# A hybrid attention and state-space layer on eight cores: weight loads placed earlier, pair outputs written ahead of their reads, row sums in two banks

## The edit

The loads of the first three gate and output weights are issued ahead of the third quarter's write, and the others up to the ninth after that quarter's reads; ScalarE casts the first six ahead of the last quarter's first GELU, and the tenth after the last. ScalarE's turn of the third quarter comes one pair earlier. Of the last quarter's pairs, the next pair's write is issued ahead of the read of the one before, with two semaphores (`g_out`, `g_outb`) in turn. The load of ScalarE's sigmoid table moves ahead of the last turn. The row sums alternate between PSUM banks 2 and 4. The list of semaphores at the end of stage C is shorter, and the state-space parameters share a semaphore with the constants.

```diff
@@ -51,10 +51,10 @@
 
 SEMS = """sig gsum consts consts2 bub_in warm memo w_in0 w_in1 w_in2 w_in3 w_in4 w_in5 w_vec w_pool x_in0 x_in1 x_in2 sq ln rstd hn hn_tp hnT u_acc u_out
 z_tp z_act z_vec z_edge acc rope_in0 rope_in1 rope_a rope_b rope_add v_out v_tiles
-ssm_in prep_v prep_a lb_b lb_a lb_x lb_tp lb pw_keep
+prep_v prep_a lb_b lb_a lb_x lb_tp lb pw_keep
 score mx neg expo esk esk_exp den rden pT pt0 pt1 pv att att_sq att_ln att_rstd att_hn att_tp att_mix
 cl_in cl_b cl_a cl ly2 kt kt_out t_zero t_put
-arg ang sin absv cos decay coef bu_pre pre swap state st_copy bu rot_v rot_sum scan rot y_acc y_out gelu g_out y_in y_in0 y_in1 y_in2 y_in3 y_bf y_bf1
+arg ang sin absv cos decay coef bu_pre pre swap state st_copy bu rot_v rot_sum scan rot y_acc y_out gelu g_out g_outb y_in y_in0 y_in1 y_in2 y_in3 y_bf y_bf1
 wg_in0 wg_in1 wg_in2 g2_in w_glu w_out glu gate gated gsq gss gms gcol gstd grs mix_s xr_in0 xr_in1 xr_in2 xr_in3 proj res res_sq
 res_std res_rstd res_hn res_tp hn2T hs_out0 hs_out1 hs_out2 hs_out3
 wu_in wu up evac tap silu act_out wd_in wd
@@ -63,8 +63,7 @@
         "prep_v prep_a lb_b lb_a lb_x lb_tp lb pw_keep score mx neg expo esk esk_exp den rden pT pt0 pt1 pv att att_sq "
         "att_ln att_rstd att_hn att_tp att_mix").split()
 PH_P = "cl_b cl_a cl ly2 kt kt_out t_zero t_put".split()
-PH_C = ("arg ang sin absv cos decay coef bu_pre pre swap state st_copy bu rot_v rot_sum scan rot y_acc y_out gelu "
-        "g_out y_in y_in0 y_in1 y_in2 y_in3 y_bf y_bf1 w_glu w_out sig").split()
+PH_C = "y_acc gelu w_out warm y_bf y_bf1 g_out g_outb".split()
 PH_D = ("glu gate gated gsq gsum gss gms gcol gstd grs mix_s proj res res_sq res_std "
         "res_rstd res_hn res_tp hn2T hs_out0 hs_out1 hs_out2 hs_out3").split()
 PH_E = "wu up evac tap silu act_out wd".split()
@@ -712,9 +711,9 @@
 
             c, m = divmod(p, 2)
             e.wait_ge(*at("gsum", p))
-            if m == 0 and c > 0:
-                e.wait_ge(*at("gms", c - 1))
-            e.matmul(ps[2][0:1, 0:8 * GC[c][1]], ones, sq2[2 * p % 4][:, 0:8 * GC[c][1]], start=(m == 0), stop=(m == 1)).then_inc(*up("gss", p))
+            if m == 0 and c > 1:
+                e.wait_ge(*at("gms", c - 2))
+            e.matmul(ps[2 + 2 * (c % 2)][0:1, 0:8 * GC[c][1]], ones, sq2[2 * p % 4][:, 0:8 * GC[c][1]], start=(m == 0), stop=(m == 1)).then_inc(*up("gss", p))
         e.wait_ge(*at("gated", "ones"))
         for k in range(24):
             if k < 20:
@@ -837,7 +836,6 @@
                 e.wait_ge(*at("z_tp", n))
                 e.activation(z_place(n), psb[4 + tp_at["z_act", n] % 2].rearrange("p (g b) -> p g b", g=8), AF.Copy).then_inc(*up("z_act", n))
             if step == "step" and n == "dt":
-                e.wait_ge(*end("ssm_in"))
                 e.wait_ge(*end("consts2"))
                 e.activation(pr["dt"], pr["dt"], AF.Exp).then_inc(*up("prep_a", "dt"))
             if step == "step" and n == "trig":
@@ -911,20 +909,21 @@
             if k < 3:
                 tables(k + 1)
             if k == 3:
-                for i in range(3):
+                for i in range(6):
                     gate_weights(i)
             for q in range(4 * k, 4 * k + 4):
                 e.wait_ge(*at("y_out", (q, 1)))
                 yy = yq(2 * q, 2)
                 e.activation(yy, yy, AF.Gelu_apprx_tanh).then_inc(*up("gelu", q))
-                if k > 0 and q % 4 == 1:
+                if k > 0 and q % 4 == (0 if k == 3 else 1):
                     by_tokens(e, k - 1)
                 if q >= 12:
-                    for i in ((3, 4, 5), (6, 7), (8,), (9,))[q - 12]:
+                    for i in ((), (6, 7), (8,), ())[q - 12]:
                         gate_weights(i)
+
+        e.activation(gs[0][:, 0:2], scalars, AF.Sigmoid).then_inc(*up("sig", "table"))
+        gate_weights(9)
         half_by_tokens()
-
-        e.activation(gs[0][:, 0:2], scalars, AF.Sigmoid).then_inc(*up("sig", "table"))
         for s in PH_C:
             e.wait_ge(*end(s))
 
@@ -1354,7 +1353,7 @@
         def sums(c):
             j0, nb = GC[c]
             e.wait_ge(*at("gss", 2 * c + 1))
-            e.tensor_copy(srow[0:1, 8 * j0:8 * (j0 + nb)], ps[2][0:1, 0:8 * nb]).then_inc(*up("gms", c))
+            e.tensor_copy(srow[0:1, 8 * j0:8 * (j0 + nb)], ps[2 + 2 * (c % 2)][0:1, 0:8 * nb]).then_inc(*up("gms", c))
         for k in range(20):
             gated(k)
             if k % 4 == 3 and k > 4:
@@ -1528,7 +1527,7 @@
                 wload(t - 1)
             if t == 9:
                 for dst, src in SSM_IN:
-                    e.dma_start(out=dst, in_=src).then_inc(*up("ssm_in", "all", 16))
+                    e.dma_start(out=dst, in_=src).then_inc(*up("consts2", "all", 16))
             xload(t)
         for s in PH_A:
             e.wait_ge(*end(s))
@@ -1550,22 +1549,36 @@
 
         gs_v = gs_d.rearrange("(t c) g n -> c g t n", t=8)
         for k in range(3):
+            if k == 2:
+                e.wait_ge(*at("rot", (11, 1)))
+                for i in range(3):
+                    gate_weights(i)
             e.wait_ge(*at("gelu", 4 * k + 3))
             e.dma_start(out=gs_d[:, 8 * k:8 * k + 8, :], in_=yq(8 * k, 8)).then_inc(*up("g_out", k, 16))
             e.wait_ge(*at("g_out", k))
             for g in range(8):
                 e.dma_start(out=yrow[k][16 * g:16 * g + 16].rearrange("p (t n) -> p t n", t=8), in_=gs_v[:, 8 * k + g]).then_inc(*up("y_in", k, 16))
-        e.wait_ge(*at("rot", (11, 1)))
-        for i in range(6):
+        for i in range(3, 9):
             gate_weights(i)
-        for q in range(12, 16):
+
+
+        def pair_out(q):
             e.wait_ge(*at("gelu", q))
-            e.dma_start(out=gs_d[:, 2 * q:2 * q + 2, :], in_=yq(2 * q, 2)).then_inc(*up("g_out", q, 16))
-            e.wait_ge(*at("g_out", q))
+            e.dma_start(out=gs_d[:, 2 * q:2 * q + 2, :], in_=yq(2 * q, 2)).then_inc(*up("g_outb" if q % 2 else "g_out", q, 16))
+
+        def pair_in(q):
+            e.wait_ge(*at("g_outb" if q % 2 else "g_out", q))
             for g in (2 * q, 2 * q + 1):
                 e.dma_start(out=z3[16 * (g - 24):16 * (g - 24) + 16].rearrange("p (t n) -> p t n", t=8), in_=gs_v[:, g]).then_inc(*up(f"y_in{q - 12}", q, 16))
-            for i in ((6, 7, 8), (9,), (), ())[q - 12]:
-                gate_weights(i)
+        pair_out(12)
+        pair_out(13)
+        pair_in(12)
+        pair_out(14)
+        pair_in(13)
+        pair_out(15)
+        gate_weights(9)
+        pair_in(14)
+        pair_in(15)
         e.dma_start(out=wus0.rearrange("p c n -> p (c n)"), in_=wup_d[0]).then_inc(*up("wu_in", 0, 16))
         e.wait_ge(*at("w_out", 8))
         e.dma_start(out=g2, in_=g2_d).then_inc(*up("g2_in", "all", 16))
```

## The computation

```python
def layer(h):                                   # one layer, D_MODEL 1024, SEQ 8192, BATCH 2
    hn = rms_norm(h, ln1_g)
    q, k, v, u = split(hn @ w_in + b_in)
    attn = sliding_window_gqa(rotary(q), rotary(k), v, sinks)      # window 128, 8 heads
    y = gelu(s5_ssm(u))                         # 32 groups of 16 channels, 64 complex states
    ssm = y * sigmoid(y @ w_glu + b_glu)        # 512 x 512
    mix = concat([rms_norm(attn, g_attn), rms_norm(ssm, g_ssm)])
    h = h + mix @ w_out                         # 1024 x 1024
    h = h + conv_ffn(rms_norm(h, ln2_g))        # up-projection, conv(3), SwiGLU, down-projection
    return rms_norm(h, lnf_g)
```

## Where the time went without the edit

| | |
|---|---|
| time, median of 3 runs | 1244.76 us (1243.15 to 1244.86) |
| profiled execution, its own time | 1241.38 us |
| its span on the slowest core | 1239.9 us (the cores: 1232.6 to 1239.9) |
| busy: TensorE / VectorE / ScalarE / GpSimd | 973.2 / 879.3 / 668.2 / 343.6 us |
| mean granted TensorE clock of that core | 0.892 of full speed |
| 612 to 624 us: busy TensorE / VectorE / ScalarE / GpSimd, granted clock | 4.35 / 10.34 / 9.26 / 0.00 us, 0.50 |
| 624 to 645 us | 0.00 / 2.19 / 8.05 / 0.00 us, 0.50 |
| 645 to 686 us | 27.55 / 23.68 / 20.90 / 30.69 us, 0.87 |
| 686 to 698 us | 11.78 / 1.42 / 1.69 / 0.00 us, 0.56 |
| 698 to 770 us | 66.02 / 65.75 / 37.90 / 0.00 us, 1.00 |

### Its profile

How to read it: one execution, slowest core, us unless ns; L and a number is a source line. 1 busy time by engine, 2 the same in 40 slices (tenths; PEclk the granted TensorE clock), 3 DMA queues, 4 the chain that set the end, 5 groups by cost and what they waited for, 6 DMA issues and landing times.

```text
span 1239.9 us, 20456 instructions; the slowest of 8 cores (1232.6 to 1239.9 us)
## 1 busy us (share of the span) xinstructions
PE 973.2 (78%) x5918; PEld 518.8 (42%) x5984; DVE 879.3 (71%) x1427; ACT 668.2 (54%) x1319; POOL 343.6 (28%) x261
## 2 busy tenths in 40 slices
PE   3799999768687633334226998999999999999997
PEld 1355454344344421122112444555555555544443
DVE  3566788889978568999826498788888888722232
ACT  4786443567778653656245255666666666611111
POOL 0523444434310010000008100465555555500000
PEclk9899999879889965556559799999999999999999
DMA  8954222211112103321770165422232223223222
GB/s 236 297 184 137 86 86 86 68 35 52 52 35 69 52 18 54 68 52 17 188 219 3 68 238 188 153 102 104 105 143 111 103 103 130 81 102 114 103 102 102
DMA packets 46413, 131.63 MB, mean 106 GB/s; under 512 B 13832, under 2 KB 18312, under 8 KB 43088
## 3 DMA queue, kind: packets, MB, share of 16 engines
q1 hardware_dynamic: 45568, 127.96, 31.9%
q0 software_dynamic: 736, 2.36, 0.6%
HBM read 107.67 MB, written 20.99 MB: 104 GB/s over the span
## 4 chain that ended last, share of the span: by engine, by line
PE 60%; DVE 17%; issue 11%; ACT 6%; DMA 4%; DVEq 1%; SPq 1%; POOL 0%; ACTq 0%; POOLq 0%
PE psum L760 25%; PE psum L786 12%; PE psum L568 6%; PE psum L535 6%; PE psum L735 3%; DMA xt<-xw 2%; DVE mx L1070 2%; ACT pbf L821 1%; ACT hnb L800 1%; DMA gs<-Zp 1%; ACT hnT L814 1%; PE psum L524 1%; DVE xr L1376 1%; DVE wv L1307 1%; PE psum L707 1%
## 5 line engine op out<-in xcount | busy, mean ns | idle before, releaser
L760 PE MATMUL psum<-hn2T,wub 128*128 128x412 bf16 (+1 forms) x1760 | 308.2, 338 | 1.3 <-ACT hn2T L969 1.3
L760 PEld LDWEIGHTS psum<-hn2T,wub 128*128 128x128 bf16 x1760 | 172.1, 98 | 136.8 <-issue 3.3
L1402 DVE SCALAR_TENSOR_TENSOR accv<-psum,cw_s,accv 128x410 f32<-128x410 f32 (+1 forms) x220 | 140.8, 640 | 52.6 <-ACT accv L987 51.7
L786 PE MATMUL psum<-wdb,actT 128*128 128x512 bf16 x689 | 151.2, 379 | 0.8
L1495 POOL TENSOR_TENSOR actT<-accg,accv 128x410 bf16<-128x410 f32 (+1 forms) x110 | 116.4, 1058 | 124.7 <-ACT accg L992 121.7
L1402 DVE SCALAR_TENSOR_TENSOR accg<-psum,cw_s,accg 128x410 f32<-128x410 f32 (+1 forms) x220 | 139.8, 635 | 4.3 <-ACT accg L987 4.3
L535 PE MATMUL psum<-winu,hnT 128*128 128x512 bf16 x478 | 125.4, 405 | 20.4 <-ACT hnT L814 16.6
L987 ACT ACTIVATE accv<-psum,cb_s,cw_s 128x410 f32<-128x410 f32 (+1 forms) x110 | 76.3, 693 | 73.5 <-PE psum L760 72.1
L814 ACT ACTIVATE hnT<-psum 128x1024 bf16<-128x1024 bf16 x64 | 65.3, 1020 | 80.5 <-PE psum L524 80.4
L786 PEld LDWEIGHTS psum<-wdb,actT 128*128 128x128 bf16 x704 | 68.9, 98 | 83.0
L987 ACT ACTIVATE accg<-psum,cb_s,cw_s 128x410 f32<-128x410 f32 (+1 forms) x110 | 76.3, 693 | 32.3 <-PE psum L760 31.7
(11 more groups left out here) (225 smaller groups left out, 1653.7 us busy)
## 6 DMA issues: line engine op xcount, KB each, us to landing
xt<-xw SPq DMA_DIRECT2D x64, 512.0 KB, 3.4
wus<-wup SPq DMA_DIRECT2D x22, 1024.0 KB, 5.5
wds<-wdown SPq DMA_DIRECT2D x22, 512.0 KB, 3.3
xr<-xo SPq DMA_DIRECT2D x16, 512.0 KB, 4.6
hs<-xr SPq DMA_DIRECT2D x16, 512.0 KB, 3.5
hr<-hs SPq DMA_DIRECT2D x16, 512.0 KB, 4.3
out<-ob SPq DMA_DIRECT2D x16, 512.0 KB, 2.9
wst<-win SPq DMA_DIRECT2D x15, 512.0 KB, 7.6
```

Of the source, the lines that this page charges most:

```text
L760: ins = e.matmul(ps[(2 * k + gv) % 8][:, 0:n + 2], wgt[:, dc, gv * 128:(gv + 1) * 128], hn2T[:, dc, t0:t0 + n + 2], start=(dc == 0), stop= ...
L786: ins = e.matmul(ps[b], actT[:, f, n * 128:(n + 1) * 128], wdb[:, f, hf * 512:(hf + 1) * 512], start=(f == 0), stop=(f == NFC - 1))
L1402: e.scalar_tensor_tensor(a, ps[(2 * k + gv) % 8][:, 1 - i:n + 1 - i], cw3[:, ch, 1 - i:2 - i], a, ALU.mult, ALU.add).then_inc(*up("tap", ( ...
```

## On the chip

The edit saved 0.9% of the run time.

With the change the kernel takes 1233.1 us, the median of 4 runs (1231.68 to 1235.96), against 1244.81 us before: a ratio of 0.991, 95% interval 0.9888 to 0.9933, so 11.7 us less (8.3 to 13.9). In the profiled executions the cores' spans were 1232.6 to 1239.9 us before and 1223.5 to 1230.4 us after; their mean fell by 9.7 us.

A forecast was written before the change was run, and what follows sets the result against it. The prediction took the kernel to be bound, where the change acts, by transfers first, then by a loop through four engines: 1244.8 - 10.5 - 2.8 = 1231.5, plus half a microsecond for transfers that meet: 1232 us, range 1227 to 1238.

The forecast's parts named there:

- two gains: From VectorE's last output to the gate's first product 10.5 us sooner; in the gate's four chunks 2.8 us less.
- The last GELU and its write: End of the state-space stage: six weights cast earlier, so last GELU begins at about 623.7 us, its write at 624.4.
- The last pair's way through memory: Before the gate: write 3.6 us and read 4.1 us, so the last pair lands at about 632 us.
- the waits after the turn: Between ScalarE's last turn and the gate's first product: 0.4 us for the last waits, the table load no longer following.
- the step from 10.5 to 8.06 us: End of the state-space stage to the gate: 10.5 us was the forecast gain, all on the path.
- The gate: TensorE's 9.6 us of waits for the row sums' copy: GpSimd bounds next, so 0.7 us per chunk, 2.8 us.
- The way to no gain: Third quarter's write behind three weight loads: last GELU 10 us later, about 1243 us; chances 0.05 within 0.2%, 0.03 slower.

The follow-up runs named there:

- the six experiments: Six kernels, each the changed one with one or two things undone, left out or moved; measured between 1231.04 and 1238.68 us.

## Review

### Why the prediction was right

The forecast was 1232 us (1227 to 1238) from 1244.8 us; measured were 1233.1 us. The way was right, and two gains were taken too large: the stretches give 9.7 us where 12.8 were forecast. That the timed difference, 11.7 us, came within 1.1 us of the forecast is in part the spread of runs, so in part luck.

**The main cause.** The end of the state-space stage became shorter: from VectorE's last output to the gate's first product the mean of eight cores went from 22.11 to 14.05 us, 8.06 of the 9.7 us that the profiled cores gained. It is all on the path, since TensorE idles through it. Two halves carry most of it. With the last quarter's pairs written and read one after the other again, the stretch took 17.60 us and the kernel 1238.68 us on a chip where the kernel before took 1245.56 us; with the first nine weight loads and their casts put back where they were, it took 16.86 us and 1238.39 us. So undoing the one loses 3.55 us, undoing the other 2.81 us. The one makes the last write wait for the previous pair's write to land, the other makes the last GELU wait behind casts. ScalarE's table load, taken out of the path, and the shorter list of waits gave 0.97 us more; no run separates these two.

**The last GELU and its write.** The prediction had ScalarE start the last GELU at once, as its casts are done by then, and the write 0.7 us later. Measured: 0.16 us after VectorE's output, and 0.69 us. Right.

**The last pair's way through memory: the term that was mis-sized.** The forecast took a write of 3.6 us and a read of 4.1 us from one core's trace of before, 7.7 us from write to turn, and half a microsecond on the whole for transfers that meet. Measured were 10.14 us, so 2.4 us more: the way from write to reads took 4.31 us, and the reads 5.83 us. The eight cores of before had 8.30 us in the mean, so one core's 7.7 us was a little short. The rest is traffic close by: without the 512 KB load of the tenth weight block, which the change puts between the last write and the last reads, the stretch took 9.30 us, with the 1.5 MB behind the reads issued later it took 9.46 us, and with neither 8.01 us. But those 1.5 MB stood behind the reads before too, so they don't explain by themselves what was added. The pairs' own overlap has a part: with both neighbours in place and the pairs one after the other the stretch took 8.92 us, and with the pairs together 10.50 us on the same chip. A smaller miss is the waits after the turn, 0.9 us where 0.4 were forecast. Most of the step from 10.5 to 8.06 us went into these two. The page "DMA: Bandwidth & Descriptors" of the Trainium skill, section "Queues, rings and completion order", says that each DMA engine consumes descriptors in ring order, but that a later one may finish its write before an earlier one. The load ahead of the reads agrees with the order, 0.84 us. What loads behind the reads cost, it doesn't say; here it was 0.68 us, measured across two chips, and no run shows by which way.

**The gate.** The prediction said that most of TensorE's 9.6 us of waiting for VectorE's copy isn't to be had, as GpSimd is nearly busy, and counted 2.8 us. The waits for the copy are gone, GpSimd runs almost without a gap, and the stretch became 1.54 us shorter (40.45 to 38.91 us); with one bank again it took 40.80 us, and TensorE waited 9.6 us for the copy as before. The mechanism was right and the size too large, because GpSimd's busy time was taken as fixed: its 20 casts went from a mean of 976 to 1123 ns on the eight cores, some 2.9 us in all, when its idle gaps closed. After the change, on the profiled core, the shortest cast took 0.52 us and half of them 1.21 us or more; each of its 16 long casts ran beside a VectorE multiply and ended 0.38 to 0.41 us after that multiply's end. The page "SBUF — State Buffer" of the Trainium skill, section "Who interferes with whom", says that a VectorE instruction with two inputs in SBUF contends with a GpSimd instruction that reads SBUF, that such contention is an exclusive lock, and that issue order decides who blocks. VectorE's multiply of `gs` with `y` has two such inputs, and the ends of the casts agree with it; in the order of starts there are exceptions, as a cast that started at 656.92 us still ended behind a multiply that started at 656.99 us. No run here took that multiply away.

**The way to no gain.** The prediction feared the three weight loads ahead of the third quarter's write. They do hold it back: its reads were issued 26.7 us ahead of VectorE's last output in place of 30.7 us, four microseconds later. But nobody needed them: VectorE doesn't wait for ScalarE there, and ScalarE was free again in time for the last GELU.

**What is not explained.** The timed difference, 11.7 us, is larger than the 9.7 us by which the profiled cores' mean fell; with an interval of 8.3 to 13.9 us the two don't contradict each other. From the small matmuls after the gate to the end of the span the cores took 0.8 us less, and stage C ended 0.8 us later; the cores differ by more than that among themselves.

### What to carry to other kernels

When a result must go through memory and back, the path is the last piece's write and read, so the issuing queue must not wait for the piece before, and the engine that produces the last piece must have no postponable work queued ahead of it. Then look at what else the same queue carries in those few microseconds: the loads that nobody needed yet, ahead of the last reads and behind them, together cost 2.1 us here (10.14 against 8.01 us), more than the two-bank row sums gained. And the busy time of the engine that bounds a loop isn't fixed when its instructions wait for another engine's: closing GpSimd's idle gaps made its casts 1123 ns long in place of 976.

### What the runs showed of the hardware that was not expected

TensorE's granted clock in the short stretch between the gate and the output projection differs from core to core in the same execution. The 34 matmuls of one element each that turn the row sums into columns, after, on core 0 and then on core 7 (windows: us from and to, length, busy times with counts, granted clock, DMA share, GB/s):

```profile
674.80:681.90 7.10, 7.05 (x35) 7.04 (x36) 0.00 (x0) 0.00 (x0) 0.00 (x0) 0.50 0.00 0
...
680.60:685.40 4.80, 4.75 (x35) 4.74 (x36) 0.00 (x0) 0.00 (x0) 0.07 (x1) 0.79 0.00 0
```

At a clock of 0.50, the lower level of 1.2 GHz, they take 7.1 us, and at a mean of 0.79 4.8 us. Ahead of them TensorE had run the gate at a mean of 0.89 on core 0 and 0.95 on core 7, but this mean doesn't decide it: two cores of before had the short form after 0.85. Before the change four of the eight cores had the short form, after it two, in the six experiments one of 48. A comparison of two single cores' traces would have shown 2.3 us of gain here that the eight cores don't have.
